# Residual and gate inside the PSUM sums of an expert loop, and a last LayerNorm of 8 tokens on four partition groups

**Profile.** The page is one execution under the profiler, slowest core; times in us unless marked ns, Lnnn a source line. Parts: engine busy times, 40 slices in busy tenths (PEclk is TensorE's granted clock), DMA queues, the critical chain, the costliest instruction groups (busy, mean ns, idle before and its releaser), DMA issues.

```text
span 1048.2 us, 12910 instructions
## 1 busy us (share of the span) xinstructions
PE 920.6 (88%) x5196; PEld 486.6 (46%) x5196; DVE 377.7 (36%) x587; ACT 190.1 (18%) x451; POOL 77.5 (7%) x76
## 2 busy tenths in 40 slices
PE   7599999998998889998759999999999999999990
PEld 5484677367884434664553333333333333333330
DVE  2038999685333332257431111111111111111118
ACT  2311223232213110011412111111011111111011
POOL 1203122020001223000020000000000000000000
PEclk9699999998998997699559999999999999999995
DMA  9996999687899999999954999999999999999999
GB/s 321 402 348 240 370 403 390 257 347 262 301 309 422 425 428 363 340 381 375 382 213 180 429 426 426 424 430 426 427 423 425 430 426 426 424 430 426 425 382 296
DMA packets 68390, 392.00 MB, mean 374 GB/s; under 512 B 4258, under 2 KB 10934, under 8 KB 46663
## 3 DMA queue, kind: packets, MB, share of 16 engines
q1 hardware_dynamic: 52160, 295.89, 71.2%
q0 software_dynamic: 8784, 81.56, 19.2%
q10 hardware_dynamic: 7408, 14.01, 3.7%
HBM read 385.73 MB, written 49.71 MB: 415 GB/s over the span
## 4 chain that ended last, share of the span: by engine, by line
PE 54%; DMA 30%; DVE 12%; issue 2%; ACT 1%; SPq 1%; POOL 0%; ACTq 0%; POOLq 0%; DVEq 0%
DMA ring<-in_w_exp_up_dram 21%; PE bank L849 15%; PE bank L440 10%; DMA ring<-in_cache_v_pages_dram,pidx 5%; PE bank L867 4%; DVE ring L1333 3%; DVE S L1337 3%; PE bank L737 3%; PE bank L450 3%; PE bank L876 3%; DMA ring<-in_w_in_dram 2%; PE bank L643 2%; PE bank L713 2%; DMA ring<-in_cache_k_pages_dram,pidx 1%; PE bank L527 1%
## 5 line engine op out<-in xcount | busy, mean ns | idle before, releaser
L849 PE MATMUL bank<-ring,hT 128*64 128x512 f32 x1024 | 226.6, 594 | 11.6 <-DMA ring<-in_w_exp_up_dram 11.6
L849 PEld LDWEIGHTS bank<-ring,hT 128*64 128x64 f32 x1024 | 85.4, 137 | 150.1 <-issue 150.1
L440 PE MATMUL bank<-hT,ring 128*128 128x264 f32 x576 | 141.2, 403 | 3.4 <-DMA ring<-in_w_in_dram 3.4
L1736 DVE TENSOR_TENSOR hT<-hT,bank 128x256 f32<-128x256 f32 x32 | 19.5, 609 | 331.9 <-ACT hT L1248 331.9
L867 PE MATMUL bank<-ring,hT 128*64 128x512 f32 x512 | 116.9, 597 | 19.5 <-DVE hT L1739 19.5
L440 PEld LDWEIGHTS bank<-hT,ring 128*128 128x128 f32 x576 | 112.2, 199 | 25.4 <-issue 5.4
L908 ACT ACTIVATE work<-bank 128x512 f32<-128x512 f32 (+7 forms) x89 | 39.0, 447 | 270.4 <-PE bank L867 183.9
L1333 DVE TENSOR_TENSOR ring<-ring,qbc 128x4096 f32<-128x4096 f32 x16 | 70.7, 4416 | 43.8 <-ACTq L916 41.9
L867 PEld LDWEIGHTS bank<-ring,hT 128*64 128x64 f32 x512 | 40.4, 136 | 75.4 <-issue 75.4
L1337 DVE TENSOR_REDUCE S<-ring 128x64 f32<-128x4096 f32 x16 | 70.6, 4414 | 0.3
L876 PE MATMUL bank<-work 64*128 64x512 f32 x272 | 67.6, 615 | 1.7 <-DVE gates L1725 1.0
(11 more groups left out here) (323 smaller groups left out, 842.0 us busy)
## 6 DMA issues: line engine op xcount, KB each, us to landing
ring<-in_w_exp_up_dram SPq DMA_DIRECT2D x32, 2048.0 KB, 21.6
ring<-in_w_exp_down_dram SPq DMA_DIRECT2D x32, 2048.0 KB, 20.1
ring<-in_w_exp_gate_dram SPq DMA_DIRECT2D x32, 2048.0 KB, 17.1
ring<-in_w_ada_dram SPq DMA_DIRECT2D x12, 2048.0 KB, 13.3
out_dram<-in_state_dil_kv_dram SPq DMA_DIRECT2D x6, 4064.0 KB
ring<-in_w_in_dram SPq DMA_DIRECT2D x11, 2048.0 KB, 20.9
out_dram<-in_state_dil_kv_dram ACTq DMA_DIRECT2D x16, 508.0 KB, 7.7
out_dram<-in_state_dil_kv_dram SPq DMA_DIRECT2D x8, 992.0 KB
```

Of the source, the lines that this page charges most:

```text
L440: i = mm(bk[:, 0:NT], w[:, k, j * P:(j + 1) * P], hT3[:, k, :], start=(k == 0), stop=(k == KC - 1))
L849: i = mm(side(2, half).rearrange("p (m n) -> p m n", m=2), xT[s][:, k, :], w[:, :, k, half * 256:(half + 1) * 256], start=(k == 0), stop=( ...
```

**Timings so far.**

- time, median of 3 runs: 1050.07 us (1049.52 to 1053.43)
- the profiled execution's own time: 1050.35 us
- its span in the trace: 1048.2 us
- PE busy: 920.6 us (88%)
- DVE busy: 377.7 us (36%)
- ACT busy: 190.1 us (18%)
- DMA packets, bytes: 68390, 392.00 MB
- chain that ended last: PE 54%, DMA 30%, DVE 12%

**Reference program.**

```python
def _hier_moe(h, ...):          # top-1 group of 4, top-2 of 8 SwiGLU experts in it
...
        return (jax.nn.silu(xblk @ w_eg[e]) * (xblk @ w_eu[e])) @ w_ed[e]
...
        f = _hier_moe(tok, w_router_g[l], b_router_g[l], w_router_e[l], b_router_e[l],
                      w_exp_gate[l], w_exp_up[l], w_exp_down[l])
        fp = f[:bsz * seq].reshape(xp.shape)
        fs = f[bsz * seq:].reshape(xs.shape)
        xp = _layer_norm(ALPHA * xp + mod_p[5] * fp, ln2_g[l], ln2_b[l])
        xs = _layer_norm(ALPHA * xs + mod_s[5] * fs, ln2_g[l], ln2_b[l])
```

**Change tried.**

- `combine` takes the prompt rows from `grow`, which VectorE makes in the loop as yrow x gate (128x512) behind each expert. Sample rows still come from `yrow`.
- Ahead of the loop the banks start with ALPHA x residual (a matmul with ALPHA x identity) in place of a combine with zeros; the residual of the sample tokens goes to columns 256 to 511 of bank 7.
- VectorE makes the scaled identity, and a matrix `quarter` that averages over the four partition groups, behind the routing tables and ahead of the loop.
- Behind the loop the sample tokens are normalized first, as 4 groups of 8 partitions x 256 columns; one matmul with `quarter` joins the mean and the mean square of the groups. The prompt tiles are normalized out of PSUM.
- GpSimd stores the sample tokens, ScalarE the two prompt tiles.

```diff
@@ -145,8 +145,10 @@
         toe_b = x[:, :, :].rearrange("p a b -> p (a b)").rearrange("p (h k) -> p h k", k=SEQ)
-        lng, lnb, g2p = (zT[:, 8 * NT + i * DM:8 * NT + (i + 1) * DM] for i in range(3))
-        g2s = qbc[0:NB, 0:DM]
+        lng, lnb = (zT[:, 8 * NT + i * DM:8 * NT + (i + 1) * DM] for i in range(2))
+        g2h = zT[:, 8 * NT + 2 * DM:8 * NT + 2 * DM + 512]
+        g2q, lngq, lnbq, xq = (qbc[:, i * 256:(i + 1) * 256] for i in range(4))
+        alpha_i, quarter = work[:, 2700:2828], work[:, 2828:2956]
         g1p = zT[:, 4 * NT:4 * NT + DM]
@@ -171,7 +173,7 @@
         tokw = work[:, 2080:2080 + 2 * NT]
-        moe8 = work[0:NB, 0:DM]
+        grow = [S[:, i * 512:(i + 1) * 512] for i in range(2)]
@@ -782,10 +784,11 @@
                 done(("g2", h), i)
-                bk = take(("g2s", h), 7)
-                for j in range(4):
-                    i = tr(bk[0:NB, j * P:(j + 1) * P], mod[:, 40 + 4 * h + j, 0:NB], ident)
-                done(("g2s", h), i)
+            bk = take("g2q", 7)
+            for k in range(KC):
+                o = 32 * (k // 2)
+                i = mm(bk[o:o + NB, k % 2 * P:(k % 2 + 1) * P], mod[:, 40 + k, 0:NB], ident, start=True, stop=True)
+            done("g2q", i)
@@ -868,21 +871,29 @@
-            def combine(s, start=False, stop=False):
+            def combine(s, stop=False):
...
                         r = slice(half * SLOT, (half + 1) * SLOT)
-                        mm(bank[5 * t + half][:, :], pick[s][r, t * P:(t + 1) * P], yrow[s][r, :], start=start, stop=stop)
+                        mm(bank[5 * t + half][:, :], pick[s][r, t * P:(t + 1) * P], grow[s][r, :], start=False, stop=stop)
                 for half in range(2):
                         i = mm(bank[7][o:o + NB, 0:256], pick[s][r, SEQ:NT], yrow[s][r, j * 256:(j + 1) * 256],
-                               start=start, stop=stop)
+                               start=False, stop=stop)
                 i.then_inc(s_comb, 1)
+            pe.wait_ge(s_alpha, 1)
             pe.wait_ge(s_pick, 1)
-            combine(1, start=True)
+            for t in range(2):
+                for h in range(2):
+                    mm(bank[5 * t + h][:, :], alpha_i, x[:, t, h * 512:(h + 1) * 512], start=True, stop=False)
+            mm(bank[7][:, :], pick[1][:, 0:P], yrow[1], start=True, stop=False)
+            for g in range(4):
+                i = mm(bank[7][32 * g:32 * g + NB, 256:512], alpha_i[0:NB, 0:NB], x[0:NB, 2, g * 256:(g + 1) * 256],
+                       start=False, stop=False)
+            i.then_inc(s_comb, 1)
             pe.wait_ge(s_round, 1)
@@ -890,14 +901,18 @@
                     pe.wait_ge(s_yrow, n)
+                    pe.wait_ge(s_grow, n)
                     pe.wait_ge(s_pick, n)
...
             pe.wait_ge(s_yrow, total)
+            pe.wait_ge(s_grow, total)
             pe.wait_ge(s_pick, total)
             combine(1, stop=True)
+            pe.wait_ge(s_q, 1)
+            mm(bank[3][:, 0:2], quarter, stat[:, 16:18], start=True, stop=True).then_inc(s_q, 1)
@@ -1200,11 +1215,13 @@
                 bk = filled(act, ("g2", h))
-                i = copy(g2p[:, h * 512:(h + 1) * 512], bk[:, :])
+                i = copy(g2h[h * SLOT:(h + 1) * SLOT, :], bk[h * SLOT:(h + 1) * SLOT, :])
                 freed(("g2", h), i, s_g2)
-                bk = filled(act, ("g2s", h))
-                i = copy(g2s[:, h * 512:(h + 1) * 512], bk[0:NB, :])
-                freed(("g2s", h), i, s_g2)
+            bk = filled(act, "g2q")
+            act.wait_ge(s_pool, 2)
+            for g in range(4):
+                i = copy(g2q[32 * g:32 * g + NB, :], bk[32 * g:32 * g + NB, 0:256])
+            freed("g2q", i, s_g2)
             turned_rows(1, 0)
@@ -1250,16 +1267,13 @@
                     copy(yrow[u % 2], bank[4][:, :]).then_inc(s_yrow, 1)
-            act.wait_ge(s_comb, act.snap(n_r * NE + 2))
-            for g in range(4):
-                copy(moe8[:, g * 256:(g + 1) * 256], bank[7][32 * g:32 * g + NB, 0:256]).then_inc(s_moe8, 1)
-            root_of(8, 0)
-            root_of(9, 1)
-            root_of(10, 2)
-            for t, (t0, tn) in enumerate(TT):
+            for n in (8, 9, 10):
+                act.wait_ge(s_var, n)
+                c = sdev[:, (0, 2, 1)[n - 8]:(0, 2, 1)[n - 8] + 1]
+                A(c, c, ACT.Sqrt).then_inc(s_sd, 1)
+            for t, (t0, tn) in enumerate(TT[0:2]):
                 act.wait_ge(s_y, t + 1)
-                dst = y_prompt[0, t0:t0 + tn, :] if t < 2 else y_sample[:, 0, :]
-                act.dma_start(dst, x[0:tn, t, :]).then_inc(s_out, 16)
+                act.dma_start(y_prompt[0, t0:t0 + tn, :], x[0:tn, t, :]).then_inc(s_out, 16)
             act.wait_ge(s_st, 16 * (3 * NB - EARLY + 3))
@@ -1718,6 +1732,12 @@
                                         ALU.mult, ALU.add))
+            link(V.tensor_scalar(alpha_i, ident, ALPHA, None, ALU.mult))
+            link(V.tensor_reduce(S[:, 0:32], ident.rearrange("p (j c) -> p c j", j=4), AX.X, ALU.add))
+            V.tensor_scalar(quarter.rearrange("p (j c) -> p j c", j=4), S[:, 0:32].unsqueeze(1).to_broadcast([P, 4, 32]),
+                            0.25, None, ALU.mult).then_inc(s_alpha, 1)
+            dve.wait_ge(s_alpha, 1)
+            V.memset(grow[1], 0.0).then_inc(s_grow, 1)
             V.memset(work[:, 512:1024 + NT], 0.0).then_inc(s_pick, 1)
@@ -1728,6 +1748,7 @@
             dve.wait_ge(s_spread, 4)
+            dve.wait_ge(s_g2, 3)
             with dve.Fori(0, n_r * (NE // UNR)) as i4:
@@ -1742,26 +1763,62 @@
                     V.tensor_tensor(pick[u % 2], pairs[:, 0:NT], pairs[:, NT:2 * NT], ALU.add).then_inc(s_pick, 1)
-
-
-            dve.wait_ge(s_ln2, 2 * 16)
-            dve.wait_ge(s_g2, 4)
+                    dve.wait_ge(s_yrow, n + 1)
+                    V.tensor_tensor(grow[u % 2], yrow[u % 2], g2h, ALU.mult).then_inc(s_grow, 1)
+
+
+            dve.wait_ge(s_ln2, 4 * 16)
             dve.wait_ge(s_comb, dve.snap(n_r * NE + 2))
-            for t, (t0, tn) in enumerate(TT):
-                xt = x[0:tn, t, :]
-                m = work[0:tn, 1024:2048]
+            m = work[:, 1024:1280]
+            mean_q, neg_q = stat[:, 18:19], stat[:, 19:20]
+
+            def sample_sums():
+
+                link(V.tensor_tensor(m, bank[7][:, 0:256], g2q, ALU.mult))
+                link(V.tensor_tensor(m, m, bank[7][:, 256:512], ALU.add))
+                link(V.bn_stats(stat[:, 4:10], m))
+                link(V.bn_aggr(stat[:, 16:18], stat[:, 4:10]))
+                V.scalar_tensor_tensor(stat[:, 17:18], stat[:, 16:17], stat[:, 16:17], stat[:, 17:18],
+                                       ALU.mult, ALU.add).then_inc(s_q, 1)
+
+            def sample_var():
+
+                dve.wait_ge(s_q, 2)
+                link(V.tensor_copy(mean_q, bank[3][:, 0:1]))
+                link(V.scalar_tensor_tensor(neg_q, mean_q, mean_q, bank[3][:, 1:2], ALU.mult, ALU.subtract))
+                V.tensor_scalar(sdev[:, 2:3], neg_q, -1.0, EPS, ALU.mult, ALU.add).then_inc(s_var, 1)
+
+            def sample_rows():
+
+                dve.wait_ge(s_sd, 9)
+                link(V.reciprocal(sdev[:, 2:3], sdev[:, 2:3]))
+                link(V.scalar_tensor_tensor(m, m, mean_q, lngq, ALU.subtract, ALU.mult))
+                V.scalar_tensor_tensor(xq, m, sdev[:, 2:3], lnbq, ALU.mult, ALU.add).then_inc(s_yq, 1)
+
+            def tile_var(t):
+
+                for h in range(2):
+                    link(V.bn_stats(stat[:, 4 + 6 * h:10 + 6 * h], bank[5 * t + h][:, :]))
+                link(V.bn_aggr(nst[:, t, :], stat[:, 4:16]))
+                V.tensor_scalar(sdev[:, t:t + 1], nst[:, t, 1:2], EPS, None, ALU.add).then_inc(s_var, 1)
+
+            def tile_rows(t, nth):
+
+                dve.wait_ge(s_sd, nth)
+                link(V.reciprocal(sdev[:, t:t + 1], sdev[:, t:t + 1]))
                 for h in range(2):
                     c = slice(h * 512, (h + 1) * 512)
-                    if t < 2:
-                        i = V.tensor_tensor(m[:, c], bank[5 * t + h][:, :], g2p[:, c], ALU.mult)
-                    else:
-                        dve.wait_ge(s_moe8, 2 * h + 2)
-                        i = V.tensor_tensor(m[:, c], moe8[:, c], g2s[:, c], ALU.mult)
-                    link(i)
-                link(V.scalar_tensor_tensor(xt, xt, ALPHA, m, ALU.mult, ALU.add))
-                rows_norm(xt, t, tn)
-                link(V.scalar_tensor_tensor(xt, xt, nst[0:tn, t, 0:1], lng[0:tn, :], ALU.subtract, ALU.mult))
-                V.scalar_tensor_tensor(xt, xt, sdev[0:tn, t:t + 1], lnb[0:tn, :], ALU.mult, ALU.add).then_inc(s_y, 1)
+                    link(V.scalar_tensor_tensor(x[:, t, c], bank[5 * t + h][:, :], nst[:, t, 0:1], lng[:, c],
+                                                ALU.subtract, ALU.mult))
+                V.scalar_tensor_tensor(x[:, t, :], x[:, t, :], sdev[:, t:t + 1], lnb, ALU.mult, ALU.add).then_inc(s_y, 1)
+
+            sample_sums()
+            tile_var(0)
```

(16 more changed lines are left out.)

**Forecast.** The prediction took the DMA engines to bound the end: VectorE's tail falls from 22.6 to 13 us, plus 0.7 for the gate multiply, saving 8 to 9, of which about 1.2 remains. Forecast 1048.8 us, range 1045.8 to 1051.0.

**Effect.** Run time stayed within half a per cent, up by 0.32%.

The changed kernel took 1053.64 us, median of 20 runs (1048.92 to 1057.23), against 1049.66 us of the kernel before in 20 runs (1045.7 to 1056.52). The ratio is 1.0032, 95% interval 1.0018 to 1.0046: slower by 3.4 us, between 1.9 and 4.8. The span of its profiled execution is 1051.1 us, where the kernel before had 1048.2.

What follows compares the result with a forecast made beforehand.

Steps and rivals of the forecast that it cites:

- the DMA engines, and not VectorE, would set the new end: Tail: VectorE done near 1036.5 us, but 9.3 us of transfers from 1036 on, packed without a gap, end at 1045.3.
- forecast: 13: Tail, VectorE behind the last combine: 8.3 us prompt tiles, 1.8 samples, about 3 small operations; 13 us in place of 22.6.
- forecast: 1.2: End of the kernel: of the 8 to 9 us VectorE saves, about 1.2 us remains, as stores meet state copies.
- the multiply by the gate would hide in the loop and cost 0.7 us behind it: Multiply between last yrow and last combine adds 0.7 us; in the loop it hides under gate_up's 7.09 us of matmuls.
- replace a combine of like length: Ahead of the loop: the alpha matmuls take about as long as the combine they replace; no us figure given.
- what comes ahead of the loop need not be followed to the end: Start, ahead of the loop: only one sentence, alpha matmuls replacing a combine of like length, with no time added.
- The stated range: Whole kernel: 1045.8 to 1051.0 us around 1048.8; slower by over 0.5% was given 0.06.

**Why the prediction was wrong: it priced the tail and not the start.**

**That the DMA engines, and not VectorE, would set the new end: right.** The prediction held that the state copies would hide the shorter LayerNorms. VectorE's part behind the last combine shrank from 22.6 to 13.3 us (forecast: 13), and of that only 1.3 us reached the stretch from the first refill of the weight ring to the end of the span (484.55 to 483.21; forecast: 1.2; 1.4 us by the means of three traces each, with the variants that leave the tail as it was). With the last five state copies left out of both kernels, the changed one was 4.1 us faster, and the same stretch 7.1 us shorter (483.86 against 476.72). In the changed kernel the copies' queue moves its last packets after 1048 us, when VectorE has been done for 7 us. The Trainium skill says in "DMA: Bandwidth & Descriptors", section "Issuing engines are not separate DMA queues", that transfers issued by different engines run on the same 16 DMA engines and interleave; the trace agrees, with 52.7% and 51.1% of the engines for the two queues in one microsecond.

**That the multiply by the gate would hide in the loop and cost 0.7 us behind it: right.** It took 0.69 us, and the last combine began 0.8 us behind ScalarE's copy that feeds it, where it had been 0.05 us. From the first refill to the `gate_up` of the last expert it took 441.5 us against 441.4.

**That the matmuls with ALPHA x identity "replace a combine of like length": wrong, and this was the step that failed.** The old starting combine took 2.46 us: 1.92 for the prompt banks and 0.54 for the samples. What replaced it took 5.01: 3.51 us for the residual of the prompt tiles, 0.95 for a matmul that starts the whole of bank 7, 0.55 for the samples. So of the 2.55 us more, 0.95 is this matmul, which had no counterpart before, and 1.6 is the prompt banks. There the count of outputs is the same, but the old matmuls contract 64 partitions, and two of them, on the upper and the lower half of the array, run at the same time: 8 in 1.99 us. Half the partitions made no matmul shorter (589 ns for one of 64 partitions, 592 ns for one of 128), it let two share the time. The new ones contract all 128 and start one after the other: 8 in 3.67 us. The Trainium skill has this in "TensorE: Matmul & The Clock Gate", section "Part 3: Packing small matmuls — row/col tiling": matmuls on separate row groups of the array overlap. The trace agrees: 0.25 us of TensorE's time for each of the halved, 0.44 us (3.51 / 8) for each of the full. Other traces repeat it: from the last copy of the listed tokens to the first `gate_up` it is 2.93 and 2.96 us in two traces with the old start, and 5.58, 5.58 and 5.61 us in three with the new one.

**That what comes ahead of the loop need not be followed to the end: wrong.** The prediction gave these matmuls one sentence and no term in its sum. The DMA engines are idle from 550 us until the first `gate_up` is over (share 0.00 to 0.02), and full soon behind the first refill (0.96 to 1.01), so the start of the refills sets the end. With the starting combine of the kernel before done four times, 7.4 us more, the kernel took 8.8 us more (6.5 to 11.1): paid in full. With it done twice, 2.5 us more, it took 1.8 us more (-0.1 to 3.7). With the changed kernel's starting matmuls moved into TensorE's wait for the gather of the listed tokens, the distance from this gather's issue to the first refill fell from 26.37 to 22.51 us and the time came back to 1.0010 of the kernel before (0.9992 to 1.0029). That agrees, but is no proof by itself: of the 3.9 us, 3.3 come from the matmuls moved away, 3.4 from transposes at a higher clock and a gather that landed 1.0 us sooner, and 2.8 were lost in a slower first `gate_up`. So the main cause that the runs show is this: 2.5 us more of TensorE work between the last copy of the listed tokens and the first `gate_up`, where the DMA engines stood idle, against 1.3 us won in the tail.

**What stays open.** 2.5 - 1.3 = 1.2 us, and the measured loss is 3.4 us, not under 1.9. The rest, 0.7 to 3.6 us, has no shown cause. It is not in the loop and not in the tail: from the first refill on, the changed kernel was the shorter one. Nothing points to the two new parameter broadcasts: with them issued behind the scatter of the listed tokens the ratio stayed at 1.0037 (1.0019 to 1.0055), though this interval does not rule out 1 or 2 us. Gather to first refill was 25.06, 25.60 and 26.37 us in three traces with the new start in place, and 21.1, 22.5, 23.2 and 23.4 in four with the old start (the added combines taken off): 3.1 us apart by their means, of which the matmuls explain 2.5. The gather itself went out at 540.8 us in the mean of four traces of the changed kernel and its variants, and at 539.1 in four of the kernel before and its variants. That is 1.7 us later, but the traces of one group lie up to 6.9 us apart, so it can as well be chance; no experiment changed that part alone.

The stated range ended at 1051.0 us. It left no room for a loss ahead of the loop, though the slices of the page before show the DMA engines half idle (digits 5 and 4) exactly there.

**What to carry to other kernels.**

In a kernel that is full on DMA, look for the stretches where the DMA engines are idle, and price every instruction that stands between the last arrival in such a stretch and the transfer that ends it: here 7.4 us added there cost 8.8 (6.5 to 11.1), while 9.3 us saved beside a full queue gave 1.3. When a matmul that contracts 64 partitions is replaced by one of 128, count the passes and not the outputs, as the halves ran in pairs here (8 in 1.99 us against 8 in 3.67). Work that needs nothing from the last arrival can go into the wait ahead of it, but look at what it leaves behind: here the move opened a new gap of 2.74 us, and the matmuls behind it ran slower.

**What was not expected of the hardware.**

- Moving the starting matmuls early kept TensorE at work through the wait for the gather, so that the transposes ran at 2.4 GHz (1.00) where they had met 1.2 (0.50) for the most part, but left it 2.74 us without work ahead of `gate_up`; the clock in the next 5 us was 0.50, and the 32 matmuls took 9.89 us in place of 7.09.
- A 512 KB store landed in 2.7 us beside idle queues, and in 8.2 and 6.8 us beside the state copies.
- The same program differs by up to 11 us from run to run (1045.7 to 1056.52 in 20 runs), so the loss of 0.3% was read from 20 runs of each, and the distances within the traces told more than the times.
